# A hybrid decoder layer on eight cores: input statistics from block products, full-height bias matmuls, gelu next to tanh

## The diff under test

- The mean of squares of tile t: TensorE multiplies each of the four 128-token blocks with itself (32 matmuls that accumulate four 128x128 products); VectorE multiplies these with the identity into a float32 tile; one float32 matmul with 1/1024 sums over the partitions and leaves the result on all of them. The same for the gMLP tiles, where VectorE takes the diagonal with an accumulating instruction, and ScalarE applies 1/1024. The products of a gMLP tile are issued one pass earlier than its statistics were.
- The bias matmuls of the gates use all 128 rows of `biasT` and `obig` instead of 33 (rows 1 to 31 and 33 on are zero in `biasT`).
- The bias of the spatial product is one 512-column matmul of 128 rows for each block instead of four of 33 rows and 128 columns.
- In the passes below `N_PRE` the Ln and Exp of the gMLP output norm move behind the tanh of the gates, the following scaling and transposes move to the next pass, and in the last passes the gelu of the output gate moves ahead of the norm's Ln and Exp, so that gelu and tanh follow each other.

```diff
-        sq = ar.alloc([KC, NT], BF16)
+        ar.off += 8192
+        dg, gjk = ar.at(sq_off + 4096, [NT], F32), ar.at(sq_off + 6144, [256], F32)
+        onesf = ar.at(sq_off + 7168, [128], F32)
...
-            e.dma_start(out=browL[32:33, :], in_=bsrow_d).then_inc(c_rowL, 16)
-            e.dma_start(out=browR[0:1, :], in_=lnb_d).then_inc(c_rowL, 16)
+            e.dma_start(out=browL[64:68, :], in_=bsrow_d).then_inc(c_rowL, 16)
+            e.dma_start(out=browR, in_=lnb_d).then_inc(c_rowL, 16)
...
             def stat(t):
                 e.wait_ge(l_sq, t + 1)
                 single(6, l_ln, t + 1)
-                group(6, NT, [(ones1024, sq[:, k, :]) for k in range(KC)]).then_inc(l_st, 1)
+                e.matmul(ps[6], lhsT=onesf, rhs=dg, start=True, stop=True).then_inc(l_st, 1)
+
+            def gram(t):
+                if t < 3:
+                    e.wait_ge(l_xc, 2 * t + 2)
+                else:
+                    e.wait_ge(l_x[t % 2], 16 * ((t - 1) // 2))
+                single(6, l_sq, t + 1)
+                for b in range(4):
+                    for k in range(KC):
+                        x = xb[t % 2][:, k, 128 * b:128 * b + 128]
+                        ins = e.matmul(ps[6][:, 128 * b:128 * b + 128], lhsT=x, rhs=x, start=(k == 0), stop=(k == KC - 1))
+                ins.then_inc(l_gm, 1)
 
             def busy(n):
 
@@ -569,8 +585,8 @@
                     p = unit(kind, t, h)
                     for j in range(2):
                         c = 2 * h + j
-                        e.matmul(p[:, j * NT:(j + 1) * NT], lhsT=biasT[0:33, b0 + c * 128:b0 + (c + 1) * 128],
-                                 rhs=obig[0:33, :], start=True, stop=False)
+                        e.matmul(p[:, j * NT:(j + 1) * NT], lhsT=biasT[:, b0 + c * 128:b0 + (c + 1) * 128],
+                                 rhs=obig, start=True, stop=False)
                         ins = e.matmul(p[:, j * NT:(j + 1) * NT], lhsT=w_[:, c, :], rhs=xcb[:, c, :], start=False, stop=True)
                     ins.then_inc(l_u, 1)
 
...
             def g_rowsum():
                 e.wait_ge(c_wsb, 1)
                 single(7, c_rsum, 2)
-                e.matmul(ps[7][0:1, :], lhsT=ones1[:, 0:1], rhs=wsr[0], start=True, stop=True).then_inc(c_rsum, 1)
-
-            def g_stat(j):
-                e.wait_ge(g_sq, j + 1)
-                single(6, g_sl, j + 1)
+                e.wait_ge(c_rset, 1)
+                for h in range(4):
+                    ins = e.matmul(ps[7][:, 0:128], lhsT=selc[:, 3 - h:131 - h], rhs=wsr[0][:, h * 128:(h + 1) * 128],
+                                   start=(h == 0), stop=(h == 3))
+                ins.then_inc(c_rsum, 1)
+
+            def g_gram(j):
+                e.wait_ge(g_x[j % 2], 16 * (j // 2 + 1))
+                single(7, g_sq, j + 1)
                 for b in range(2):
                     for k in range(KC):
-                        ins = e.matmul(ps[6][:, b:b + 1], lhsT=sqg[:, k, b * 128:(b + 1) * 128], rhs=ones1024[:, 0:1],
-                                       start=(k == 0), stop=(k == KC - 1))
+                        x = xg[j % 2][:, k, b * 128:(b + 1) * 128]
+                        ins = e.matmul(ps[7][:, 128 * b:128 * b + 128], lhsT=x, rhs=x, start=(k == 0), stop=(k == KC - 1))
                 ins.then_inc(g_st, 1)
 
             def g_uv(b):
@@ -627,12 +647,10 @@
                 e.wait_ge(g_ws, 2 * j + 2)
                 single(0, g_y, j + 1)
                 for b in range(2):
+                    e.matmul(ps[b], lhsT=browL, rhs=browR, start=True, stop=False)
                     for h in range(4):
                         hs = slice(h * 128, (h + 1) * 128)
-                        e.matmul(pair[0][:, b * 512 + h * 128:b * 512 + (h + 1) * 128], lhsT=wsr[b][:, hs], rhs=vb[b][:, hs],
-                                 start=True, stop=False)
-                        ins = e.matmul(pair[0][:, b * 512 + h * 128:b * 512 + (h + 1) * 128], lhsT=browL[0:33, hs],
-                                       rhs=browR[0:33, hs], start=False, stop=True)
+                        ins = e.matmul(ps[b][:, hs], lhsT=wsr[b][:, hs], rhs=vb[b][:, hs], start=False, stop=(h == 3))
                 ins.then_inc(g_sp, 1)
 
             def g_trans(j):
@@ -671,6 +689,7 @@
                 group(7, NM, [(ones1024, osq[:, k, :]) for k in range(KC)]).then_inc(o_ps, 1)
 
             e.wait_ge(c_ms, 1)
+            gram(0)
             stat(0)
             e.wait_ge(c_wf, 8)
             project(0, 0)
@@ -680,23 +699,29 @@
                 gr = N_PRE <= t + 1
                 project(t + 1, 1)
                 if t == -1:
+                    gram(1)
                     stat(1)
+                elif t < NS - 2 and t != N_PRE:
+                    gram(t + 2)
                 if i is not None:
                     o_ystat(i)
-                if j3 is not None:
-                    if j3 == 0:
-                        e.wait_ge(c_id, 1)
+                if j3 is not None and t > N_PRE:
                     g_trans(j3)
                 if t == 1:
                     k_stat()
                 if t == 4:
                     g_rowsum()
                 if j1 is not None:
-                    g_stat(j1)
                     g_uv(2 * j1)
                     g_uv(2 * j1 + 1)
+                if j3 is not None and t <= N_PRE:
+                    if j3 == 0:
+                        e.wait_ge(c_id, 1)
+                    g_trans(j3)
                 if 0 <= t < NS - 2 and t != N_PRE:
                     stat(t + 2)
+                if t == N_PRE:
+                    gram(t + 2)
                 if j2 is not None:
                     if j2 == 0:
                         e.wait_ge(c_rowL, 32)
@@ -734,6 +759,8 @@
                     k_keys(kv(t))
                 if kv(t) in (2, 3):
                     k_values(kv(t) - 2)
+                if g1(t + 1) is not None:
+                    g_gram(g1(t + 1))
                 if i is None and kv(t) is None and t >= 0:
                     busy(12)
                 if i is not None:
...
             def g_rowsum():
                 e.wait_ge(c_rsum, 1)
                 e.wait_ge(c_ms, 1)
-                A(browL[0:1, :], ps[7][0:1, :], AF.Copy).then_inc(c_rsum, 1)
+                A(browL[0:32, :], ps[7][0:32, 0:128], AF.Copy).then_inc(c_rsum, 1)
 
             def g_rstd(j):
-                e.wait_ge(g_st, j + 1)
+                e.wait_ge(g_sq, j + 1)
                 if j >= 2:
                     e.wait_ge(g_ge, 4 * (j - 1))
-                d = gs[:, 2 * (j % 2):2 * (j % 2) + 2]
-                scale_by_exp(d, ps[6][:, 0:2], g_sl, j + 1, -0.5).then_inc(g_sr, 1)
+                q = slice(2 * (j % 2), 2 * (j % 2) + 2)
+                A(gs[:, q], gsq[:, q], AF.Ln, scale=1.0 / 1024.0, bias=EPS).then_inc(g_sl, 1)
+                e.wait_ge(g_sl, j + 1)
+                A(gs[:, q], gs[:, q], AF.Exp, scale=-0.5).then_inc(g_sr, 1)
 
             def g_gelu(b):
                 e.wait_ge(l_u, lpos[("UV", b, 0)] + 1)
@@ -1106,11 +1135,8 @@
                     p = lpair("Y", n, u)
                     e.wait_ge(l_u, lpos[("Y", n, u)] + 1)
                     A(flat(yw[n % 3][:, 4 * u:4 * u + 4, :]), p, AF.Copy)
-                    if u == 0:
-                        if n:
-                            e.wait_ge(o_ps, n)
-                        else:
-                            e.wait_ge(l_st, NS)
+                    if u == 0 and n:
+                        e.wait_ge(o_ps, n)
                     A(flat(osq[:, 4 * u:4 * u + 4, :]), p, AF.Square).then_inc(o_ev, 1)
 
             def o_prstd(n):
...
@@ -1173,12 +1199,19 @@
                 if j2 is not None:
                     g_ysq(2 * j2)
                     g_ysq(2 * j2 + 1)
+                if j3 is not None and t <= N_PRE:
+                    g_tev(j3)
+                if j2 is not None and t == N_PRE:
                     g_yrstd(j2)
                 tanh(t + 1, 0)
                 cast(t + 1, 1)
                 if i is not None:
                     o_evac(2 * i)
                 tanh(t + 1, 1)
+                if N_PRE <= t + 1 < NS - 1:
+                    o_gelu(t + 1 - N_PRE)
+                if j2 is not None and t < N_PRE:
+                    g_yrstd(j2)
                 if t == NS - 2:
                     decay(NS - 1)
                     o_ysq(2)
@@ -1186,8 +1219,6 @@
                     k_evac(kv(t))
                 if i is not None:
                     o_prstd(2 * i)
-                if N_PRE <= t + 1 < NS - 1:
-                    o_gelu(t + 1 - N_PRE)
 
             def a_sqx(i):
                 if i < NMT:
@@ -1370,14 +1401,14 @@
                 for k in range(KC):
                     TS(dst[:, k, :], stage[:, k, :], V(k), ALU.mult).then_inc(done, 1)
 
-            def square(t):
-                if t >= 3:
-                    e.wait_ge(l_x[t % 2], 16 * ((t - 1) // 2))
-                else:
-                    e.wait_ge(l_xc, 2 * t + 2)
+            def diagonal(t):
```

(64 more changed lines are left out.)

## The computation

```python
def rms_norm(x, g):
    return x * lax.rsqrt(jnp.mean(x * x, axis=-1, keepdims=True) + EPS) * g

def gmlp_group(zu, zv, ln_v_g, ln_v_b, w_s, b_s):      # 4 heads of 128, chunks of 128 tokens
    u = gelu(zu)
    v = layer_norm(gelu(zv), ln_v_g, ln_v_b)
    ws = where(causal, w_s, 0)
    s = einsum('htp,bnphd->bnthd', ws, v_in_chunks) + b_s
    return u * s

def rglru_group(xr, gr, ...):
    xc = causal_dwconv(xr, conv_w, conv_b)
    r = sigmoid(blockdiag(w_a) @ xc + b_a)
    i = sigmoid(blockdiag(w_x) @ xc + b_x)
    a = exp(-8 * r * softplus(-lam))
    h = scan(a, sqrt(1 - a * a) * (i * xc))
    return gelu(gr) * h

z = rms_norm(x, n_pre_mix) @ w_in;  zu, zv, xr, gr = split(z)
y = concat(rms_norm(gmlp_group(zu, zv)), rms_norm(rglru_group(xr, gr))) @ w_out
h = x + rms_norm(y, n_post_mix)
# then: memory cross-attention and SwiGLU, each with norms and a residual
```

## Baseline

| | us |
|---|---|
| time, median of 2 runs | 1365.49 (1363.38 to 1367.6) |
| profiled execution, its own time | 1362.08 |
| its span, slowest of 8 cores | 1360.5 (cores: 1348.0 to 1360.5) |
| granted TensorE clock, mean of that core | 0.951 of full |
| TensorE busy | 1207.3 (89%) |
| VectorE busy | 752.3 (55%) |
| ScalarE busy | 735.9 (54%), of it 106.5 in 83 table loads |
| chain that ended last | TensorE 59%, ScalarE 14%, VectorE 10%, issue 8%, DMA 7% |

### Its profile

The page is one execution under the profiler, slowest core; times in us unless marked ns, Lnnn a source line. Parts: engine busy times, 40 slices in busy tenths (PEclk is TensorE's granted clock), DMA queues, the critical chain, the costliest instruction groups (busy, mean ns, idle before and its releaser), DMA issues.

```text
span 1360.5 us, 22593 instructions; the slowest of 8 cores (1348.0 to 1360.5 us)
## 1 busy us (share of the span) xinstructions
PE 1207.3 (89%) x8657; PEld 836.6 (61%) x8657; DVE 752.3 (55%) x999; ACT 735.9 (54%) x1051; POOL 71.7 (5%) x82
## 2 busy tenths in 40 slices
PE   1779789899999978967979998989999999999996
PEld 0223334344434433535768887778888888888885
DVE  2589797989899777677465555213131313313131
ACT  2666666777778657479557677414233333423332
POOL 1001000000000000011101110100000000000000
PEclk9789989899999989989889999889999999999998
DMA  8465949234553144047876969890110101011000
GB/s 211 147 94 102 149 81 143 49 42 75 136 81 60 14 80 62 17 85 147 135 147 116 170 118 175 119 157 17 47 64 1 63 1 63 16 48 63 1 32 32
DMA packets 87947, 114.30 MB, mean 84 GB/s; under 512 B 2337, under 2 KB 68257, under 8 KB 86818
## 3 DMA queue, kind: packets, MB, share of 16 engines
q0 software_dynamic: 51296, 62.66, 32.3%
q1 hardware_dynamic: 36546, 50.20, 11.8%
HBM read 133.56 MB, written 33.55 MB: 123 GB/s over the span
## 4 chain that ended last, share of the span: by engine, by line
PE 59%; ACT 14%; DVE 10%; issue 8%; DMA 7%; SPq 1%; ACTq 0%; DVEq 0%; POOLq 0%
ACT mem L957 12%; PE pmem L931 11%; PE pmem L916 10%; PE pmem L913 10%; PE pmem L551 7%; PE pmem L545 5%; DMA mem<-xsT 4%; PE pmem L664 3%; DVE mem L1353 3%; DMA mem<-w_down 3%; DVE mem L1361 3%; PE pmem L825 2%; PE pmem L574 2%; PE pmem L572 2%; PE pmem L514 2%
## 5 line engine op out<-in xcount | busy, mean ns | idle before, releaser
L957 ACT ACTIVATE mem<-pmem 128x512 f32<-128x512 f32 (+7 forms) x322 | 250.6, 800 | 428.7 <-PE pmem L916 194.2
L1361 DVE SCALAR_TENSOR_TENSOR mem<-mem 128x512 f32<-128x512 f32 (+4 forms) x472 | 315.8, 736 | 145.6 <-ACT mem L957 139.1
L957 ACT ACTIVATE mem<-mem 128x512 f32<-128x512 f32 (+7 forms) x342 | 291.3, 892 | 53.7 <-DMA mem<-xsT 21.1
L1353 DVE TENSOR_TENSOR mem<-mem 128x1024 f32<-128x1024 f32 (+5 forms) x94 | 151.3, 1624 | 109.9 <-ACT mem L957 91.2
L1353 DVE TENSOR_TENSOR mem<-mem,pmem 128x512 bf16<-128x512 f32 (+1 forms) x96 | 69.6, 731 | 252.6 <-ACT mem L957 244.0
L916 PE MATMUL pmem<-mem 128*128 128x256 bf16 x1408 | 182.5, 273 | 0.0
L913 PE MATMUL pmem<-mem 128*128 128x256 bf16 x1408 | 182.5, 273 | 0.0
L551 PE MATMUL pmem<-mem 128*128 128x512 bf16 x640 | 158.4, 405 | 16.2 <-DVE mem L1353 16.2
L931 PE MATMUL pmem<-mem 128*128 128x256 bf16 x1408 | 158.7, 275 | 4.5 <-DMA mem<-w_down 4.5
L931 PEld LDWEIGHTS pmem<-mem 128*128 128x128 bf16 x1408 | 138.8, 99 | 22.0 <-issue 4.8
L957 ACT ACT_TABLE_LOAD x83 | 106.5, 1283 | 81.2 <-PE pmem L574 41.3
(11 more groups left out here) (81 smaller groups left out, 869.8 us busy)
## 6 DMA issues: line engine op xcount, KB each, us to landing
h1d<-mem POOLq DMA_DIRECT2D x16, 1024.0 KB, 10.1
mem<-h1d SPq DMA_DIRECT2D x16, 1024.0 KB, 5.9
mem<-xsT POOLq DMA_DIRECT2D x13, 1024.0 KB, 11.4
h1d<-xsT SPq DMA_DIRECT2D x8, 1024.0 KB, 9.8
outT<-mem SPq DMA_DIRECT2D x16, 512.0 KB, 2.8
mem<-xsT SPq DMA_DIRECT2D x6, 1024.0 KB, 17.4
mem<-w_in SPq DMA_DIRECT2D x3, 2048.0 KB, 14.2
mem<-w_gate POOLq DMA_DIRECT2D x8, 704.0 KB, 14.8
```

What stands on the lines that cost most here:

```text
L957: return e.activation(out=out, in_=in_, func=func, **kw)
L1353: return e.tensor_tensor(out=out, in0=a, in1=b, op=op)
L1361: return e.scalar_tensor_tensor(out=out, in0=a, scalar=s, in1=b, op0=op0, op1=op1)
```

## On the chip

Slower: a run takes 1.8% more time than it did.

The changed kernel takes 1384.0 us (median) against 1362.3 us for the kernel before: a ratio of 1.0181, 95% interval 1.0149 to 1.0212. It is slower by 1.8%; forecast were 1336.5 us (range 1318 to 1356), 29 us under the 1365.5 us known then. In some executions the cores of one die run at a lower granted clock and the time is longer (one of the changed kernel took 1475.6 us); the ratios leave these out.

A forecast was written before the change was run, and what follows sets the result against it. TensorE and VectorE together were taken to hold the loop's pass (47.3 and 47.7 us busy of 50). Gains of 27, 6 and 6 us made 39; less 10 for added waits gave 1336.5 us, range 1318 to 1356.

The forecast's parts named there:

- the bias matmuls: Gate bias matmuls and partners in the token-mixer loop: 0.32 us each against 0.216; full height saves 1.7 us a pass.
- The spatial product: In the loop, it loses six of its sixteen small matmuls and the alternation of row heights, saving about 1.7 us.
- the table loads: ScalarE, near four table loads a pass at 1.28 us: two should go, 2.5 us, though not the fullest engine.
- the 39: Summed gain in us: 27 in nine gMLP passes, at most 6 in four early passes, 6 in three own passes.
- the size of TensorE's work: Added TensorE work in the loop: 48 Gram matmuls at 0.056, 2.7 us, plus a float32 matmul, say 0.9; net 1.5 back.
- the named danger: Gram matmuls run at 0.1 us or more from weight loads and TensorE stalls on late tiles, eating all gains: 1370 us.
- the statistics counted as a gain on VectorE: VectorE exchanges 2.29 us for a product of about 0.7 and saves half as much on the gMLP square: 2 us less.
- 10 us for the new waits: Deduction of 10 us in the loop: TensorE needs the input tile earlier and stands behind VectorE's diagonal.

## Afterwards

### Why the prediction was wrong

Forecast were 1336.5 us, 29 us faster than the 1365.5 us known then; measured were 1384.0 us, 22 us slower than the 1362.3 us of the kernel before in the same comparison and outside the stated range of 1318 to 1356. The main cause is where the readers of the block products stand. (A block product is a 128-token block of a tile multiplied with itself on TensorE; its diagonal, read by VectorE, holds the sums of squares that the normalisation needs.) VectorE used to square the tiles, work that needs only a transferred tile; now it waits in its program for TensorE's products before it can evacuate the next projection (copy it out of the matmul buffers), and TensorE waits for that evacuation. With both statistics put back as they were and the rest of the change kept, the kernel took 1334.3 us: the block products cost 49.7 us, and everything else gained 27. With every operation of the change kept and the readers moved behind the evacuation, the kernel took 1356.2 us, so some 28 of the 49.7 are their place.

**Right: the bias matmuls.** The forecast took a bias matmul of 33 rows and its 128-row partner from 0.32 us each to 0.216 and measured 0.22. It put the excess down to the alternation of heights; the trace shows the excess gone at full height. The cause of it stays open. One weight load is recorded with 93 to 96 ns in these pairs, about as long as the excess, so loads that no longer overlap the matmuls would explain it as well. The Trainium skill, TensorEngine Tiling (Array Packing), section Key Properties, says that changing the tiling mode drains TensorE; whether 33 rows count as another mode no run here shows. The spatial product kept its forecast too: sixteen small matmuls at 0.16 us each, 2.6 in all, became two of 512 columns and eight of 128, 0.90 us in the chain of the kernel with the gMLP statistics put back; the forecast saved 1.7.

**Right: the table loads.** 83 became 67, 1.283 us each, where two in each of nine passes would be 18. The kernel with only these parts, the full-height bias matmuls and the moved scaling and transposes was 27 us faster than before, where the forecast had 29 for the whole. That the totals are alike is chance: the 29 were 39 less 10 for new waits, and the 39 held a gain from the statistics that doesn't exist. How a pass that saves 2 us on TensorE, 2 on VectorE and 2.5 on ScalarE gets 3 us shorter, the sum behind the 39 didn't derive either. The shares of the bias matmuls and of the tables within the 27 us weren't measured apart.

**Right: the size of TensorE's work.** 32 products took 1.80 us, 0.056 each as forecast, so the named danger, products at 0.1 us because of their weight loads, didn't come, nor did TensorE stall on late tiles (0.8 us ahead of the input products in the whole execution). Issued on top of the old sums and read by nobody, all products cost 7.9 us; in that kernel the granted clock was also higher (0.969 to 0.972 against 0.958 to 0.964), so their cost at an equal clock may be larger.

**Wrong: the statistics counted as a gain on VectorE.** The sum booked 2 us a pass for the shorter diagonals, as if VectorE's busy time were the limit. It was at 47.7 us of 50 in the stretch read, which looked like one; over 190 to 490 us of the same execution it was at 259.8 of 300. But the square of the gMLP tile (1.22 us) and that of the input tile (2.29 us) needed nothing from TensorE and ran beside it, the second while TensorE made the projection whose result VectorE needs next. Taking them out and putting in waits made VectorE less busy and later: 232.2 us busy from 190 to 490 us against 276.3 with the squares back, in a kernel that is 50 us faster.

**Wrong, and the step that turned the sign: 10 us for the new waits.** The forecast saw that TensorE would need tiles earlier and "stands behind VectorE's diagonal", but looked at only one direction and gave the 10 us no working. The costly direction is the other: VectorE behind TensorE, twice a pass; products and readers cost 49.7 us. In 190 to 490 us it waited 45.5 us for the gMLP products, which TensorE issues only after the last gates of the pass, and 18.0 us for the input products, which come behind the second half of the projection. In one pass VectorE ended its state at 338.25 us and stood 8.40 us; the evacuation followed at 347.84 and the projection at 349.21. TensorE in turn stood 18.9 us for evacuations in the same 300 us, 2.9 before, and 18.6 for ScalarE ahead of its filler matmuls (whose results nobody reads), 4.4 before. That is a ring: products, diagonal, evacuation, projection, products. A semaphore wait on VectorE holds all that is behind it in its program; the Trainium skill, PSUM — Partial Sum Buffer, section Engine vs sequencer instructions, calls the VectorE queue strict FIFO (first in, first out), and the trace agrees: the evacuation's input had been ready since the projection's end at 337.14 us, and it ran behind the diagonal nonetheless.

**How far this is shown.** The gMLP statistics put back alone gave 1356.8 us, the input statistics put back alone 1373.4 us. With every operation kept and both diagonals placed behind the second half of the evacuation (and ScalarE's Ln and Exp of the gMLP statistic later in the pass, to match), the wait for the products fell from 63.5 to 5.0 us and the kernel took 1356.2 us; with only the gMLP diagonal moved, the wait reappeared at the input products (18.0 grew to 44.9 us) and the time was 1373.3 us. So of the 49.7 us some 28 are placement (1384.0 - 1356.2; by the interval of the ratio 14 to 34) and some 8 TensorE's work net of the clock (1342.2 - 1334.3). What remains, some 14 us between the kernel with moved diagonals and that with unread products (1356.2 - 1342.2), is not settled. The traces suggest two reasons. One is the granted clock, 0.959 to 0.967 in the first and 0.969 to 0.972 in the second: 0.01 of TensorE's 1182 us of busy time would be up to 12 us (an estimate, as if all of it lay on the path). The other is that the diagonals now stand behind the evacuation, ahead of the clamp on whose chain the next Ln, gelu and gates wait, while the squares had stood ahead of it in time that was idle anyway (39.0 us of waits for the projection against 15.0). No run isolates either. Nor was a kernel run without the filler matmuls, twelve of which (2.59 us) stand between the projection and the last gates in every such pass, before and after the change alike, and so ahead of the gMLP products.

**Where it was on the clock of the whole.** The loss is in the loop: its last scan started at 653.1 us in the mean of the eight cores, 21.9 us later than the 631.2 before; in the mean their spans grew by 25.5 us, so 3.6 came behind the loop. With both statistics put back it started at 603.5 us, with both diagonals behind the evacuation at 626.1 and with unread products at 608.3.

### What to carry to other kernels

Before moving an elementwise operation from one engine to another, look at what it waits for, not only at how long it takes: work that depends on a transfer alone fills the gaps of an in-order engine, and a shorter operation that depends on the other engine turns the same gap into a wait and passes it on. If it must depend, put the reader behind the instructions that the other engine is waiting for, here behind the evacuation, and check every point of the pass, since a wait taken away at one shows up at the next. Two engines near 95% busy in one stretch of a ring weren't two limits here: less busy time on both came with a slower kernel.

### What the runs showed of the hardware

The float32 matmul of 512 columns is two instructions, 0.86 us together in the chain, half of the eight bf16 matmuls that it replaces (8 x 0.216):

```profile
214.86 0.86 PE pmem L543 x2
```

Sixteen or thirty-two 128-column matmuls, each with its own weight load, run at 0.056 us each, though one weight load alone is recorded with 98 ns: the loads overlap the matmuls. The granted clock of TensorE in 190 to 490 us was 0.94 to 0.95 over the eight cores of the changed kernel, 0.96 to 0.98 both in the kernel before and with both statistics put back. It didn't follow the busy time of TensorE in that stretch: 254 to 259 us in the changed kernel, 277 to 284 before, 264 to 267 with both statistics put back. What part of the loss the clock is wasn't measured; 0.03 of some 257 us would be about 8 us in this stretch (an estimate).
